# Moving angle tables, constants, an input pair and its transposes within the opening stage of a hybrid decoder layer

**Profile.** How to read it: one execution, slowest core, us unless ns; L and a number is a source line. 1 busy time by engine, 2 the same in 40 slices (tenths; PEclk the granted TensorE clock), 3 DMA queues, 4 the chain that set the end, 5 groups by cost and what they waited for, 6 DMA issues and landing times.

```text
span 814.5 us, 9139 instructions; the slowest of 8 cores (805.9 to 814.5 us)
## 1 busy us (share of the span) xinstructions
PE 687.5 (84%) x3236; PEld 538.0 (66%) x3236; DVE 498.0 (61%) x956; ACT 360.5 (44%) x634; POOL 352.7 (43%) x273
## 2 busy tenths in 40 slices
PE   3968899899899999865166799869798999999994
PEld 2636666566578888754045567658686888888883
DVE  2688877868989999999979877441531111111114
ACT  2034222316833777655542344652634344344341
POOL 2000110000901666544502443153247688888883
PEclk9998777777879999997578899989999999999998
DMA  9833543153001211104002000043663466565611
GB/s 264 287 103 103 166 133 115 53 155 104 1 1 59 98 52 52 52 0 104 0 1 78 0 1 2 1 143 111 224 207 131 156 193 193 183 202 170 198 48 52
DMA packets 22492, 85.45 MB, mean 105 GB/s; under 512 B 2608, under 2 KB 5040, under 8 KB 19760
## 3 DMA queue, kind: packets, MB, share of 16 engines
q1 hardware_dynamic: 22448, 84.88, 32.8%
HBM read 73.33 MB, written 9.44 MB: 102 GB/s over the span
## 4 chain that ended last, share of the span: by engine, by line
PE 44%; DVE 39%; issue 5%; ACT 5%; POOL 3%; DMA 2%; SPq 1%; DVEq 0%; POOLq 0%; ACTq 0%
PE bank L1454 10%; PE bank L1445 9%; DVE hits_long L1167 9%; PE bank L1447 9%; PE bank L1446 9%; DVE hits_short L1167 5%; PE bank L1434 4%; DMA area_b<-in_x_seq 2%; PE bank L1584 2%; DVE stats L918 2%; DVE cand_i L1180 2%; DVE keep_i L1185 1%; DVE area_d L1199 1%; DVE key_i L1188 1%; POOL rstd L481 1%
## 5 line engine op out<-in xcount | busy, mean ns | idle before, releaser
L1454 PE MATMUL bank<-area_a,area_b 128*128 128x256 f32 x512 | 113.7, 384 | 2.5 <-ACT area_d L730 2.5
L1454 PEld LDWEIGHTS bank<-area_a,area_b 128*128 128x128 f32 x512 | 98.4, 193 | 16.6 <-issue 3.1
L612 POOL TENSOR_TENSOR area_l_parts<-area_b,area_l_parts 128x1024 fp32r<-128x1024 f32 x36 | 85.5, 2400 | 31.7 <-ACT area_l_parts L808 31.7
L612 POOL TENSOR_TENSOR area_l_parts<-area_c,area_l_parts 128x1024 fp32r<-128x1024 f32 x34 | 81.7, 2431 | 21.2 <-ACT area_l_parts L808 21.2
L1454 PE MATMUL bank<-area_d,area_a 128*128 128x320 f32 x256 | 90.6, 520 | 0.0
L1445 PE MATMUL bank<-area_l_parts,keys_parts 128*128 128x512 f32 x208 | 82.9, 398 | 4.0 <-DVE area_l_parts L1303 2.6
L1434 PE MATMUL bank<-ident,area_b 128*128 128x128 f32 x336 | 58.5, 312 | 29.4 <-DVE area_b L933 11.5
L1447 PE MATMUL bank<-area_l_parts,keys_parts 128*128 128x512 f32 x208 | 81.6, 392 | 0.0
L1446 PE MATMUL bank<-area_l_parts,keys_parts 128*128 128x512 f32 x208 | 81.5, 392 | 0.0
L1454 PEld LDWEIGHTS bank<-area_d,area_a 128*128 128x128 f32 x256 | 58.4, 234 | 25.5 <-issue 6.0
L1434 PEld LDWEIGHTS bank<-ident,area_b 128*128 128x128 f32 x336 | 44.0, 158 | 45.8 <-issue 18.2
(11 more groups left out here) (299 smaller groups left out, 1447.4 us busy)
## 6 DMA issues: line engine op xcount, KB each, us to landing
area_b<-in_ffn_w_up SPq DMA_DIRECT2D x22, 512.0 KB, 4.6
area_c<-in_ffn_w_up SPq DMA_DIRECT2D x22, 512.0 KB, 4.1
area_b<-in_x_seq SPq DMA_DIRECT2D x16, 512.0 KB, 7.7
h_spill<-area_a SPq DMA_DIRECT2D x8, 1024.0 KB, 5.9
area_a<-h_spill SPq DMA_DIRECT2D x8, 1024.0 KB, 5.7
area_b<-in_ffn_w_down SPq DMA_DIRECT2D x12, 512.0 KB, 4.0
area_c<-in_ffn_w_down SPq DMA_DIRECT2D x10, 512.0 KB, 3.9
ring<-in_w_out SPq DMA_DIRECT2D x8, 512.0 KB, 5.2
```

The source lines that it names most:

```text
L612: pool.tensor_tensor(low, ring_of(m)[0], high.bitcast(f32), ALU.subtract).then_inc(split_low, 1)
L1454: return pe.matmul(dst, left, right, start=start, stop=stop)
```

**Old kernel.**

| quantity | value |
|---|---|
| time, median of 3 runs (lowest to highest) | 822.42 us (822.12 to 822.53) |
| the profiled execution: its own time, its span | 816.26 us, 814.5 us (core 2) |
| spans of the 8 cores | 805.9 to 814.5 us |
| mean granted TensorE clock, cores 0 to 3 and 4 to 7 (medians) | 0.908 and 0.929 |
| busy share of the span: TensorE, VectorE, ScalarE, GpSimd | 84%, 61%, 44%, 43% |
| the chain that ended last: TensorE, VectorE | 44%, 39% |
| ScalarE's first table load | at 12.71 us, 1.28 us long, just before its first `own` copy |
| TensorE: index-query product, query product | 16.90 us for 17.25 us, 33.99 us for 13.90 us |
| VectorE: rope of the index queries, of the queries | from 47.61 us, from 53.16 us |
| VectorE: `s5_constants`, `rg_constants` | from 62.33 us to 68.80 us, from 77.62 us to 83.23 us |

**Task.**

```python
h = layer_norm(x, ln_emb_g, ln_emb_b)                    # (2048, 1024)
proj = h @ w_in[i]                                       # (1024, 2120)
u_s5, x_rg, g_rg, q, k, v, qi, ki, wi = jnp.split(proj, pts, axis=-1)
y_s5 = s5_mixer(u_s5, s5_lam_re, s5_lam_im, s5_log_step, ...)
y_rg = rglru_mixer(x_rg, g_rg, ...)                      # uses softplus(-lam)
y_at = dsa_mixer(q, k, v, qi, ki, wi, positions)         # rope on q, k, qi, ki; top 256 keys
mix = jnp.concatenate([y_s5, y_rg, y_at], axis=-1) @ w_out[i]
h = layer_norm(ALPHA * h + mix, ln1_g[i], ln1_b[i])
...                                                      # SwiGLU FFN, gate, second layer_norm

def rope_tables(positions, dim):
    inv = ROPE_THETA ** (-jnp.arange(0, dim, 2, dtype=jnp.float32) / dim)
    ang = positions.astype(jnp.float32)[..., None] * inv
    return jnp.cos(ang)[:, :, None, :], jnp.sin(ang)[:, :, None, :]

# in s5_mixer
step = jnp.exp(log_step)[:, None]
mag = jnp.exp(lr * step)
ar, ai = mag * jnp.cos(li * step), mag * jnp.sin(li * step)
den = lr * lr + li * li
cr, ci = ((ar - 1) * lr + ai * li) / den, (ai * lr - (ar - 1) * li) / den
```

**Change tried.** It reorders work, and adds or removes none:

- ScalarE takes the exponentials of the constants ahead of the copies of its `own` turns.
- VectorE makes the angles after the first pair's normalisation and before the second pair's; then come both constant chains, ahead of the index queries' rope. The third pair's normalisation comes after that rope, and the queries' rope after the low parts of the index queries.
- The load of the second x pair is issued before that of `w_q`.
- TensorE puts the four turns of the second x pair behind the first four steps of the query product and the four turns of the rotated index queries behind the last four. The key loop is entered on the index queries' ropes alone.
- The waits on VectorE's set-up counter follow the new order.

```diff
--- before.py
+++ after.py
@@ -60,7 +60,6 @@
 LAST_SCANS = (5, 6, 7)
 
 
-RG_CONSTANTS_AT = 1
 POWERS_AT = {3: slice(0, 2), 5: slice(2, 3), 7: slice(3, 4)}
 PHASES_AT = {9: (1, 2, 4, 8, 16), 11: (32, 64), 13: (128,)}
 CHOICE = 4
@@ -130,7 +129,7 @@
 NRAW = len(RAW)
 
 SETUP_ANGLES = 4 + 2 * 9 + 10
-SETUP_POWERS = SETUP_ANGLES + 15 + 2 * 6 + 3 + 2 + 4 * 6
+SETUP_POWERS = SETUP_ANGLES + 28 + 15 + 2 * 6 + 3 + 2 + 4 * 6
 SETUP_STEPS = SETUP_ANGLES + 28 + 15 + 2 * 6 + 3 + 4 * 6 + 2 + 8 * 6
 
 LOW_ON_DVE = tuple(range(1, CUT_AT["up", 0], 2))
@@ -412,10 +411,10 @@
             sp.dma_start(pos_i[:, :], positions).then_inc(pos_loaded, 16)
             for i in range(4):
                 sp.dma_start(w_qi_t[:, 2 * i:2 * i + 2, :], w_qi[:, 2 * i:2 * i + 2, :]).then_inc(qi_loaded[i], 16)
+            for n in (2, 3):
+                x_load(n)
             for i in range(2):
                 sp.dma_start(w_q_t[:, 4 * i:4 * i + 4, :], w_q[:, 4 * i:4 * i + 4, :]).then_inc(q_loaded[i], 16)
-            for n in (2, 3):
-                x_load(n)
             sp.dma_start(w_kv_t, w_kv).then_inc(kv_loaded, 16)
             sp.dma_start(blk[:, :], blocks).then_inc(blocks_loaded, 16)
             sp.dma_start(w_gates[:, :, :, :], gate_blocks).then_inc(blocks_loaded, 16)
@@ -666,13 +665,11 @@
                     normed_turn(("h", b, k), hT[b % 2], 2 * k, 0)
 
             act.wait_ge(const_loaded, 16)
-            for k in range(4):
-                normed_turn(("own", k), own_hT, 2 * k, 0)
-
-
             act.activation(s5c[:, 3, :], s5c[:, 2, :], ACT.Exp).then_inc(act_setup, 1)
             chain(act.activation(rgc[:, 7, :], rgc[:, 3, :], ACT.Abs), act_setup, 2)
             act.activation(rgc[:, 8, :], rgc[:, 7, :], ACT.Exp, scale=-1.0).then_inc(act_setup, 1)
+            for k in range(4):
+                normed_turn(("own", k), own_hT, 2 * k, 0)
             act.wait_ge(dve_setup, 1)
             act.activation(s5c[:, 5, :], s5c[:, 4, :], ACT.Exp).then_inc(act_setup, 1)
             act.wait_ge(dve_setup, SETUP_ANGLES)
@@ -979,7 +976,6 @@
                 link(dve.tensor_tensor(dst[1], dst[1], tmp, ALU.add))
 
             norm_tiles((0, 1))
-            norm_tiles((2, 3))
 
 
             lr, li, step, mag = k_(0), k_(1), k_(3), k_(5)
@@ -998,6 +994,7 @@
                                    inv_f[:, :].unsqueeze(1).to_broadcast([P, GT, 32]), ALU.mult))
             reduce_angle(tmp_a, tmp_b, tmp_c, tmp_d)
             assert setup_n[0] == SETUP_ANGLES
+            norm_tiles((2, 3))
             ar, ai, nr, den, cr, ci, t1, t2 = (k_(i) for i in (12, 13, 14, 15, 16, 17, 18, 19))
             a1, a2, a4 = (ar, ai), (k_(14), k_(15)), (k_(10), k_(22))
 
@@ -1046,6 +1043,8 @@
                 link(dve.tensor_tensor(k_(27), mag, mag, ALU.mult))
                 link(dve.tensor_tensor(k_(27), k_(27), k_(27), ALU.mult))
                 link(dve.tensor_tensor(k_(27), k_(27), k_(27), ALU.mult))
+            def phase_seeds():
+
                 link(dve.tensor_copy(phase[:, :, 0, 0], k_(26)))
                 link(dve.tensor_copy(phase[:, :, 1, 0], k_(25)))
 
@@ -1075,17 +1074,15 @@
                                     [phase[:, :, c, m - 1:m].to_broadcast([P, NST, m]) for c in (0, 1)],
                                     product_t[:, 0:NST * m].rearrange("p (i t) -> p i t", i=NST))
 
-            norm_tiles((4, 5))
-
             dve.wait_ge(act_setup, 5)
+            s5_constants()
+            rg_constants()
             for r in range(R):
                 dve.wait_ge(qi_ready, 2 * r + 2)
                 rope([(bank[2 * r][:, 0:256], 0, 4), (bank[2 * r + 1][:, 0:256], 4, 4)], r, HEADS, iq_dup[r])
                 dve.tensor_scalar(w_idx[:, r, :], bank[2 * r + 1][:, WI_AT:WI_AT + HEADS], (HEADS * HD) ** -0.5, None,
                                   ALU.mult).then_inc(w_taken, 1)
-            for r in range(R):
-                dve.wait_ge(q_ready, r + 1)
-                rope([(bank[4 + r][:, :], 0, HEADS)], r, HEADS, q_dup[r])
+            norm_tiles((4, 5))
 
             def low_query(kind, r, a, scale):
                 label = (kind, r, a)
@@ -1109,7 +1106,11 @@
                 for a in (0, 1):
                     low_query("iq", r, a, 1.0)
 
-            s5_constants()
+            phase_seeds()
+            for r in range(R):
+                dve.wait_ge(q_ready, r + 1)
+                rope([(bank[4 + r][:, :], 0, HEADS)], r, HEADS, q_dup[r])
+
             for b in range(NB):
                 if b + 2 < NB:
                     norm_tiles((R * (b + 3), R * (b + 3) + 1))
@@ -1121,8 +1122,6 @@
                     if g:
                         low_key(g - 1)
 
-                    if g == RG_CONSTANTS_AT:
-                        rg_constants()
                     if g == min(POWERS_AT):
                         dve.wait_ge(blocks_loaded, 16 * BLOCKS)
                     if g in POWERS_AT:
@@ -1434,9 +1433,9 @@
                     ins = pe.transpose(tbank[t % 2][:, i * P:(i + 1) * P], src, ident[:, :])
                 ins.then_inc(turned, 1)
 
-            def x_turn(label, first):
+            def x_turn(label, first, parts=range(4)):
                 pe.wait_ge(normed, first + 2)
-                for k in range(4):
+                for k in parts:
                     turn(label + (k,), [x_tile[(first + r) % 4][:, c * P:(c + 1) * P]
                                         for c in (2 * k, 2 * k + 1) for r in (0, 1)])
 
@@ -1468,6 +1467,15 @@
                     ins = whole(bank[2 * r + 1][:, 0:TAIL], left, w_qi_t[:, k, 256:256 + TAIL], k == 0, k == KT - 1)
                     if k == KT - 1:
                         ins.then_inc(qi_ready, 1 if r else 2)
+            def query_turn(kind, dup, before, r, a):
+                pe.wait_ge(rope_summed, before + r + 1)
+                turn((kind, r, a), [dup[r][:, P * (4 * a + h):P * (4 * a + h + 1)] for h in range(4)])
+
+            def query_turns(kind, dup, before):
+                for r in range(R):
+                    for a in (0, 1):
+                        query_turn(kind, dup, before, r, a)
+
             for k in range(KT):
                 if k % 4 == 0:
                     pe.wait_ge(q_loaded[k // 4], 16)
@@ -1475,20 +1483,14 @@
                     ins = whole(bank[4 + r][:, :], own_hT[:, k, r * P:(r + 1) * P], w_q_t[:, k, :], k == 0, k == KT - 1)
                     if k == KT - 1:
                         ins.then_inc(q_ready, 1)
-
-
-            x_turn(("h", 0), R)
-
-            def query_turns(kind, dup, before):
-                for r in range(R):
-                    pe.wait_ge(rope_summed, before + r + 1)
-                    for a in (0, 1):
-                        turn((kind, r, a), [dup[r][:, P * (4 * a + h):P * (4 * a + h + 1)] for h in range(4)])
-
-            query_turns("iq", iq_dup, 0)
+                if k < 4:
+                    x_turn(("h", 0), R, (k,))
+                else:
+                    query_turn("iq", iq_dup, 0, *divmod(k - 4, 2))
+
             pe.wait_ge(kv_loaded, 16)
 
-            pe.wait_ge(rope_summed, 2 * R)
+            pe.wait_ge(rope_summed, R)
             pe.wait_ge(w_taken, R)
 
             def key_turn(g):
```

**Forecast.** The prediction took VectorE's order to bound the first 65 us; 6.7 us from earlier key products plus 1.5 us in the key loop minus 1 us for the clock made 7.2 us, giving 815.2 us, range 811.5 to 819.5 us.

**Outcome.** The kernel now needs 0.8% less time.

| | before | after |
|---|---|---|
| time, median (lowest to highest) | 822.27 us (822.10 to 822.53), 4 runs | 815.82 us (814.56 to 816.60), 4 runs |
| ratio | 1 | 0.992, 95% interval 0.9903 to 0.9937 |
| profiled execution: its own time, slowest span | 816.26 us, 814.5 us | 814.56 us, 812.7 us |
| key products start, median of the 8 cores | 65.7 us | 58.6 us |
| index scores start | 185.6 us | 173.9 us |

The kernel is 6.45 us faster (822.27 - 815.82). The last four lines are medians of the eight cores, read from the timelines of the two profiled executions, and they have a trap. The kernel after leads by 7.1, 11.7 and 13.9 us and then loses it all before the end.

The account below looks back on a forecast made before the run.

Parts of the forecast that it names:

- main cause: Opening 65 us: VectorE makes the angles in its 14.03 us of idle time; key products start at 59, 6.7 us gained.
- key loop's term of 1.5 us: Key loop: VectorE has 11.7 us less to do, but TensorE is busy 17 to 18 of 20 us; 1.5 us gained.
- step on the turns: Query product: TensorE's turns hide in it, except the third index-query turn, which waits for VectorE's first low part until about 51.7.
- clock term: Before the key loop: TensorE has less rest, after a clock fall to about 0.8 between 40 and 80 us; 1 us lost.
- rival of a lower clock for 30 us: TensorE-bound stretches: low level some 30 us longer at 0.76 costs 9.5 us, about 824.5 us; chance of slower 0.04.
- table load: Opening: ScalarE's table load of 1.28 us leaves the path, already counted in the 6.7 us.

**Why the prediction was right, and which steps missed.**

The prediction said that VectorE's order bounds the first 65 us, that making the angles in its idle time starts the key products 6.7 us sooner, that the key loop adds 1.5 us and the clock takes 1 us: 815.2 us. Measured were 815.82 us, 6.45 us below the 822.27 of before.

**The main cause holds.** Before, VectorE sat idle for 14 us until the second x pair landed at 25.4 us, made the angles behind it and reached the first rope at 47.6 us. With the angles made in that idle time the rope starts at 39.0 us (predicted 39.8), the third pair is normalised by 50 us (predicted 51), the third index turn comes at 50.8 us (predicted 51.7) and the key products start at 58.8 us (predicted 59, before 65.7). With the angles alone put back behind the second pair, all else as in the new kernel, the key products started at 69.2 us and the index scores at 182.3 and 185.8 us on its two cores with a clock of 0.90 or more in the key loop; on the same chip the old kernel had 182.1 to 186.0 and the new one 175.0 to 180.2. So with this one move taken back the lead is gone, and the other moves hold none of it, as far as two cores can show. With only the two constant chains put back, the angle move kept, the lowest time on that chip was 807.4 us, against 817.1 us without the angle move and 813.1 us for the old kernel. What the move brings by itself in the old kernel was not run. The earlier load is part of it: with the pair loaded behind the query weights again the key products started at 62.7 us, 2.7 us later than with it ahead.

**The key loop's term of 1.5 us had about the right size from a wrong premise.** On cores of like clock (0.90 or more) the stretch from the first key product to the first index score took a median of 117.4 us before (12 cores) and 115.4 us after (11 cores), 2.0 us less; on the one chip that ran both it was 117.4 and 116.8 us, 0.6 us less. The prediction took it that VectorE has 11.7 us less to do there, both constant chains, and that busy TensorE lets little of it through. The traces show 4.1 us less (98.0 and 93.9 us busy): the first chain stood in part ahead of the first key product, and part of the queries' rope has taken its place. What left the loop is the other chain, 5.6 us on the path in its second step: the third key block starts a median of 29.4 us behind the first key product before and 27.9 us after, so 1.5 of the 2.0 us come from there. With both chains put back, the key products started at 53.7 us, but TensorE then waited 7.25 us in the first key block, and the index scores started at 175.9 to 177.7 us on four cores at a clock of 0.88 to 0.93, where the new kernel had a median of 175.0 in all its traces and 177.6 on the same chip. Moving the constants ahead of the key products is a trade, not a shown gain.

**The step on the turns missed.** The prediction let TensorE's turns hide in the query product as part of the gain, except for one wait. With the turns put behind the product again the key products started at 56.6 to 58.3 us on six cores at a clock of 0.97 to 1.00 up to there, against a median of 60.0 us with them inside. The interleaving costs some 2 us: the third index turn waits 2.49 us for VectorE's first low part in the middle of the product, and four products behind that wait took 2.92 us instead of 1.88 us. So VectorE's order was not the only bound of the opening.

**The clock term missed its place and, there, its sign.** The prediction took off 1 us for less rest of TensorE ahead of the key loop, from a fall of the clock to about 0.8 between 40 and 80 us. From 60 to 80 us the cores of before stood at 0.78 to 0.88 and those of the new kernel at 0.83 to 1.00, and over the loop the cores of like clock had 0.90 to 0.94 in both. The 0.76 that core 2 of before showed from 100 us on belonged to four cores of that execution, which had 0.79 to 0.84 over the loop; its other four had 0.90 to 0.94. A loss can only be sought later: from the first index score to the end the kernel before took a median of 624.4 us on one chip (8 cores), the new kernel on its four cores of like clock there 627.6, 627.5, 623.2 and 621.3 us, and the new kernel with its turns put back 626.3 to 628.1 us on six cores of another. So nothing to 3 us are given back in that part, and why is open.

**How near the time came is in part luck.** The new kernel's profiled execution spent 276.5 to 281.1 us in the last stage at a clock of 0.90 to 0.92, some 15 us more than the 264 us that the stage took at 0.99, and the prediction has no term for that. Its other three timed executions had mean clocks of 0.885 to 0.912, like the 0.890 to 0.900 of the profiled one. The four of before, at 822.10 to 822.53 us, have no record by core, so it isn't known whether they lost as much. The lead at the index scores, on cores of like clock, was 10.3 us in the first pair of traces and 5.8 us on the chip that ran both; the 6.45 us of the first table lie between, but no run ties them to one of the two.

**The rival of a lower clock for 30 us did not come.** It would have given about 824.5 us (815.2 + 9.5 is 824.7). In the profiled pair the stretch from 600 to 700 us ran at 0.93 after the change and 1.00 before it (430 and 454 products), and a lead of 13.9 us at the first output product was gone at the end. Run side by side on one chip, both kernels did 454 products in that stretch at 1.00, and the last stage took 264 to 265 us on all cores but two of the new kernel and one of the old (266.5). So the new order does not bring that loss with it. Whoever had only the two profiles would have read it as the price of the change.

**The table load left TensorE's path, but not the one that counts.** The prediction counted ScalarE's table load of 1.28 us as part of the gain. With it out of the way the index-query product starts 4.03 us behind TensorE's first turn instead of 5.36 us, but VectorE takes up the rope only at 39.0 us, 5.5 us after that product's end at 33.5 us, so no run shows a gain from it at the key products.

**What to carry to other kernels.**

Look for the engine that decides the order, find its idle time ahead of a late transfer, and put work there that depends on nothing late (here 10.9 us of angles in 14 us of waiting); with that move taken back the whole lead was gone. Work that only changes its place between a stage and the loop behind it brought nothing that could be told from zero here, since both were on the path: ask what takes its old place. A turn interleaved into a long product pays only if its inputs are there, since here a wait in the middle also slowed the products behind it. Before a late loss is blamed on an early change, run both kernels on one chip and compare the stage's products per microsecond and its granted clock.

**What the runs showed of the hardware.**

A wait of 2.49 us in the middle of a dense product was followed by products at 1.2 GHz: from 51 to 53 us the granted clock of that core was 0.50, and four products took 2.92 us instead of 1.88 us (3.76 us would be the whole of them at half the rate). Behind a wait of 2.92 us in the kernel with the late load four took 2.98 us. In the kernel with the constants back, where TensorE did not wait there, the clock was 1.00 from 17 to 53 us, nearly up to the key products, on all eight cores.

There is a third level between 1.2 and 2.4 GHz. Granted clock of the kernel after in its first trace, core 1, and of the kernel before in the pair on one chip, cores 4 and 6, columns as above:

```profile
25.00:39.00 14.00, 14.00 (x47) 9.18 (x46) 11.35 (x61) 1.02 (x2) 1.36 (x3) 0.81 0.84 294
```

```profile
240.00:340.00 100.00, 100.00 (x382) 84.92 (x381) 92.16 (x154) 60.88 (x135) 48.42 (x40) 0.81 0.21 63
240.00:340.00 100.00, 93.31 (x431) 81.61 (x430) 93.95 (x150) 66.70 (x145) 54.28 (x44) 1.00 0.18 63
```

In the first stretch all four cores of that die stood at 0.81. In the second, cores 4 and 5 stood at 0.81 and cores 6 and 7, on the same die and in the same stage, at 1.00. The Trainium skill (TensorE: Matmul & The Clock Gate, Seeing it yourself) describes a limiter of peak current that takes a whole die to 13/16 of the clock, 0.8125, once three of its cores run dense matmuls, and holds it while the load lasts. The trace agrees with the level. It agrees with the die acting as one in the first stretch and not in the second, where the level came on one pair of cores. Nor did it last as long as the load did: in the first trace of the kernel after it came and went many times, among them in the last stage, and in the pair on one chip it was absent from that stage in before and on six cores of after.

ScalarE's first table load went from 12.71 us, ahead of its first copy, to 0.72 us, where it waits for nothing, at the same 1.28 us. The Trainium skill (ScalarE: Activation LUTs, What ACT_TABLE_LOAD costs) gives about 1283 ns for the load, and the trace agrees.
